# Band attention per head instead of per query block, with the bias added before the exponential

## What was changed

The items become the 8 heads. For a head, each of the 8 key blocks is multiplied with all the query blocks that see it (1 to 4 at once), into two regions of PSUM, A (the tile before, absent at t = 0) and B (the current tile), 1280 columns and 3 banks each. VectorE adds the bias to the scores, one add per key block, into float32 staging that shares the buffers `tmp`; ScalarE takes the exponential of a region at once. The value products and the row sums each gather 8 matmuls in one bank. The reciprocal becomes exp(-ln(x)) on ScalarE, here and in the memory attention. The bias is laid out with its key blocks in reverse order.

```diff
-        E = sb("E", [128, 8, 5 * 128], BF16)
+        BT = sb("BT", [128, 8, 5 * 128], BF16)
...
-        expS = sb("expS", [128, 2, 640], F32)
-        PT = sb("PT", [128, 3, 640], BF16)
-        PTm = sb("PTm", [128, 2, 2, T], BF16)
-        small = sb("small", [128, 4, 128], F32)
+        PT = sb("PT", [128, 2, 2560], BF16)
...
-            items = [(p, h) for p in range(4) for h in range(8)]
...
-            for n in range(len(items) + 1):
-                if n < len(items):
-                    att_S(n, *items[n])
-                if n >= 1:
-                    att_PV(n - 1, *items[n - 1])
+            if t > 0:
+                regA = [(prv, 3, 0, 4, 0), (prv, 2, 0, 3, 512), (prv, 0, 0, 1, 896), (prv, 1, 0, 2, 1024)]
+                rA = [-1, -2, -4, -3]
+            else:
+                regA, rA = [], []
+            regB = [(cur, 0, 0, 4, 0), (cur, 1, 1, 3, 512), (cur, 3, 3, 1, 896), (cur, 2, 2, 2, 1024)]
+            rB = [0, 1, 3, 2]
...
+            def att_S(h):
+                for (ri, base, blks, rs) in regions:
+                    for (sl, blk, plo, npr, off) in blks:
+                        mm(ps[:, base + off: base + off + 128 * npr], kT[:, sl, h, 128 * blk:128 * blk + 128],
+                           qT[:, h, 128 * plo:128 * (plo + npr)], True, True,
+                           [("kT", sl, h)] + QK_ALL(h), [("ps", 3 * ri + (off // 512))])
+
+            def att_EW(h):
+                hb = h % 2
+                for (ri, base, blks, rs) in regions:
+                    st = stg(ri)
+                    for (sl, blk, plo, npr, off), r in zip(blks, rs):
+                        kb0 = plo - r
+                        dve(lambda st=st, base=base, off=off, npr=npr, kb0=kb0: V.tensor_tensor(
+                            st[:, off:off + 128 * npr], ps[:, base + off: base + off + 128 * npr],
+                            BT[:, h, 128 * kb0:128 * (kb0 + npr)], ALU.add),
+                            [("ps", 3 * ri + (off // 512)), ("BT", h)], [("tmp", 3 * ri + i) for i in range(3)])
+                    act(PT[:, hb, 1280 * ri:1280 * ri + 1280], st[:, 0:1280], AF.Exp, stg_keys(ri), [("PT", hb, ri)])
+
+            def att_PV(h):
...
+                for which, (bk, lhs_of) in enumerate(((6, None), (7, ones1))):
+                    i = 0
+                    for (ri, base, blks, rs) in regions:
+                        for (sl, blk, plo, npr, off) in blks:
...
+                            mm(pbank(bk, 128 * plo, 128 * npr), lhsT,
+                               PT[:, hb, 1280 * ri + off:1280 * ri + off + 128 * npr],
+                               i == 0, i == nblk - 1, rk + [("PT", hb, ri)], [("ps", bk)])
+                            i += 1
+                ti = 6
+                act(tmp[:, ti, 0:T], pbank(7), AF.Ln, [("ps", 7)], [("tmp", ti)])
+                act(tmp[:, ti, 0:T], tmp[:, ti, 0:T], AF.Exp, [("tmp", ti)], [("tmp", ti)], scale=-1.0)
+                dve(lambda: V.tensor_tensor(tmp[:, ti, 0:T], tmp[:, ti, 0:T], R[:, h, :], ALU.mult),
+                    [("tmp", ti), ("R", h)], [("tmp", ti)])
+                dve(lambda: V.tensor_tensor(qT[:, h, :], pbank(6), tmp[:, ti, 0:T], ALU.mult),
+                    [("ps", 6), ("tmp", ti)], QK_ALL(h))
+
+            att_S(0)
+            for h in range(8):
+                att_EW(h)
+                if h + 1 < 8:
+                    att_S(h + 1)
+                att_PV(h)
...
-                dve(lambda: V.reciprocal(tmp[:, ti, 0:T], pbank(bd)), [("ps", bd)], [("tmp", ti)])
+                act(tmp[:, ti, 0:T], pbank(bd), AF.Ln, [("ps", bd)], [("tmp", ti)])
+                act(tmp[:, ti, 0:T], tmp[:, ti, 0:T], AF.Exp, [("tmp", ti)], [("tmp", ti)], scale=-1.0)
...
-        bt[l] = g.transpose(3, 0, 1, 2)
+        bt[l] = g.transpose(3, 0, 1, 2)[:, :, ::-1, :]
```

More of the change, by code:

```diff
@@ L393, in layer_setup @@
                 r = h % 2
-                S.dma("sp", expS[:, r, :], dr["biasT"][l, h], "bias", (), [("expS", r)])
-                act(E[:, h, :], expS[:, r, :], AF.Exp, [("expS", r)], [("E", h)])
+                sv = tmp[:, 2 * r:2 * r + 2, :].rearrange("p a b -> p (a b)")[:, 0:640]
+                sk = [("tmp", 2 * r), ("tmp", 2 * r + 1)]
+                S.dma("sp", sv, dr["biasT"][l, h], "bias", (), sk)
+                dve(lambda sv=sv, h=h: V.tensor_copy(BT[:, h, :], sv), sk, [("BT", h)])
             S.op("dve", lambda: V.memset(ucar[:], 0.0), (), ["ucar"])
@@ new lines, in tile, with stg, stg_keys, reg_banks @@
+            rB = [0, 1, 3, 2]
+            regions = []
+            if t > 0:
+                regions.append((0, 0, regA, rA))
+            regions.append((1, 1536, regB, rB))
+            QK_ALL = lambda h: [("qT", h, p) for p in range(4)]
+            def stg(ri):
+                return tmp[:, 3 * ri:3 * ri + 3, :].rearrange("p a b -> p (a b)")
+            def stg_keys(ri):
+                return [("tmp", 3 * ri + i) for i in range(3)]
+            def reg_banks(ri):
+                return [("ps", 3 * ri + i) for i in range(3)]
@@ new lines, in att_PV @@
+            def att_PV(h):
+                hb = h % 2
+                nblk = sum(len(rg[2]) for rg in regions)
+                for which, (bk, lhs_of) in enumerate(((6, None), (7, ones1))):
+                    i = 0
+                    for (ri, base, blks, rs) in regions:
+                        for (sl, blk, plo, npr, off) in blks:
+                            lhsT = vv[:, sl, blk, 128 * h:128 * h + 128] if which == 0 else ones1[:]
+                            rk = [("vv", sl, h // 2, blk // 2)] if which == 0 else ["ones1"]
+                            mm(pbank(bk, 128 * plo, 128 * npr), lhsT,
[9 more added lines that the diff above has]
+                    [("ps", 6), ("tmp", ti)], QK_ALL(h))
@@ L598, in mem_S @@
                        [("mkT", hh), ("R", 12 + hh)], [("ps", b)])
-                    act(PTm[:, pb, mb, :], pbank(b), AF.Exp, [("ps", b)], [("PTm", pb, mb)])
+                    act(PT[:, pb, 1280 * mb:1280 * mb + T], pbank(b), AF.Exp, [("ps", b)], [("PT", pb, mb)])
             def mem_PV(hh):
@@ L604, in mem_PV @@
                 for mb in range(2):
-                    mm(pbank(bo), mv[:, mb, 128 * hh:128 * hh + 128], PTm[:, pb, mb, :], mb == 0, mb == 1,
-                       [("mv", hh // 2), ("PTm", pb, mb)], [("ps", bo)])
+                    mm(pbank(bo), mv[:, mb, 128 * hh:128 * hh + 128], PT[:, pb, 1280 * mb:1280 * mb + T], mb == 0, mb == 1,
+                       [("mv", hh // 2), ("PT", pb, mb)], [("ps", bo)])
                 for mb in range(2):
-                    mm(pbank(bd), ones1[:], PTm[:, pb, mb, :], mb == 0, mb == 1,
-                       [("PTm", pb, mb), "ones1"], [("ps", bd)])
+                    mm(pbank(bd), ones1[:], PT[:, pb, 1280 * mb:1280 * mb + T], mb == 0, mb == 1,
+                       [("PT", pb, mb), "ones1"], [("ps", bd)])
                 ti = tmpi()
-                dve(lambda: V.reciprocal(tmp[:, ti, 0:T], pbank(bd)), [("ps", bd)], [("tmp", ti)])
+                act(tmp[:, ti, 0:T], pbank(bd), AF.Ln, [("ps", bd)], [("tmp", ti)])
+                act(tmp[:, ti, 0:T], tmp[:, ti, 0:T], AF.Exp, [("tmp", ti)], [("tmp", ti)], scale=-1.0)
                 dve(lambda: V.tensor_tensor(tmp[:, ti, 0:T], tmp[:, ti, 0:T], R[:, 8 + hh, :], ALU.mult),
```

## The computation

```python
def chunk_band_attention(q, k, v, q_g, k_g, rel_table):
    ...
    q = rms_norm(q, q_g) * (dh ** -0.5)
    k = rms_norm(k, k_g)
    ...
    scores = scores + relative_bias(rel_table).astype(jnp.float32)
    valid = (jnp.arange(nc)[:, None] - N_PREV + jnp.arange(N_BAND)[None, :]) >= 0
    scores = jnp.where(valid.reshape(1, 1, nc, 1, N_BAND, 1), scores, -1e30)
    p = jax.nn.softmax(scores.reshape(bsz, h, nc, CHUNK, N_BAND * CHUNK), axis=-1)
    ...
    out = jnp.einsum('bhnqk,bnkhd->bnqhd', p[:, :, :, :, 0], vp[:, 0:nc])
    for j in range(1, N_BAND):
        out = out + jnp.einsum('bhnqk,bnkhd->bnqhd', p[:, :, :, :, j], vp[:, j:j + nc])
    return out.reshape(bsz, s, h * dh)

def reference(...):
    for l in range(DEPTH):
        ...
        yb = (yb * jax.nn.silu(b_z)) @ w_branch_b[l]
        ...
        merged = (jax.nn.sigmoid(g_a + b_gate[l, 0]) * ya
                  + jax.nn.sigmoid(g_b + b_gate[l, 1]) * yb
                  + jax.nn.sigmoid(g_m + b_gate[l, 2]) * ym)
        x = x + merged @ w_out[l]
    return x
```

## The kernel as it stood

| what | value |
|---|---|
| time, median of 2 runs | 10378.34 us (10095.0 and 10661.68) |
| time of the profiled execution | 10132.69 us |
| its span, slowest core | 10131.6 us |
| spans of the 8 cores | 10068.0 to 10131.6 us |
| TensorE matmul busy | 8784.7 us (87%) |
| VectorE busy | 3364.9 us (33%) |
| ScalarE busy | 3296.2 us (33%) |
| granted TensorE clock, core 0, mean | 0.914 |
| attention items, reciprocal `small<-ps` | 512, 487.1 us on VectorE |
| attention items, `PT<-expS,E` | 512, 395.9 us on VectorE |
| TensorE idle ended by `DVE PT L567` | 444.7 us |

### Its profile

The page is one execution under the profiler, slowest core; times in us unless marked ns, Lnnn a source line. Parts: engine busy times, 40 slices in busy tenths (PEclk is TensorE's granted clock), DMA queues, the critical chain, the costliest instruction groups (busy, mean ns, idle before and its releaser), DMA issues.

```text
span 10131.6 us, 134323 instructions; the slowest of 8 cores (10068.0 to 10131.6 us)
## 1 busy us (share of the span) xinstructions
PE 8784.7 (87%) x49608; PEld 4891.2 (48%) x50216; DVE 3364.9 (33%) x5163; ACT 3296.2 (33%) x5325; POOL 291.6 (3%) x292
## 2 busy tenths in 40 slices
PE   1866688889898998989896898989989898998989
PEld 0432355445455554645553355554645555454545
DVE  1141142242524224252422424234252424325241
ACT  1221132332423434242333423334242333424232
POOL 1011001100000000000000000000000000000000
PEclk9977889989898998989898898999989898998978
DMA  9999999995252443525254352533525353453524
GB/s 149 175 155 151 194 176 199 205 164 179 108 181 95 171 162 113 179 105 183 92 177 154 113 183 104 178 130 131 181 107 180 109 183 109 147 175 111 179 86 143
DMA packets 769951, 1524.06 MB, mean 150 GB/s; under 512 B 355360, under 2 KB 617760, under 8 KB 619808
## 3 DMA queue, kind: packets, MB, share of 16 engines
q1 hardware_dynamic: 305952, 1364.42, 39.6%
q0 software_dynamic: 463360, 151.01, 17.4%
HBM read 1599.21 MB, written 218.10 MB: 179 GB/s over the span
## 4 chain that ended last, share of the span: by engine, by line
PE 74%; issue 10%; DVE 8%; DMA 4%; ACT 1%; POOL 1%; another core or an unknown queue 0%; DVEq 0%; SPq 0%; ACTq 0%; POOLq 0%
PE ps L251 74%; DVE PT L567 4%; DMA osl<-x 2%; DVE tmp L611 2%; POOL wsc L72 1%; DVE small L581 1%; DMA xs<-x 1%; ACT tmp L261 1%; DMA wb<-wsc 1%; DVE XN L347 1%; DVE small L582 0%; ACT XN L261 0%; DVE tmp L612 0%; DMA wsc<-w_branch_m 0%
## 5 line engine op out<-in xcount | busy, mean ns | idle before, releaser
L251 PE MATMUL ps<-hT,wb 128*128 128x512 bf16 (+1 forms) x24192 | 5526.1, 386 | 343.7 <-DMA wb<-wsc 204.8
L251 PEld LDWEIGHTS ps<-hT,wb 128*128 128x128 bf16 x24704 | 2446.3, 99 | 3336.7 <-issue 612.5
L261 ACT ACTIVATE tmp<-tmp 128x512 f32<-128x512 f32 (+1 forms) x2376 | 1494.4, 629 | 226.2 <-ACT tmp L261 10.4
L651 DVE TENSOR_TENSOR tmp<-tmp,ps 128x512 f32<-128x512 f32 x768 | 527.8, 688 | 2569.4 <-PE ps L251 2540.3
L261 ACT ACTIVATE tmp<-ps 128x512 f32<-128x512 f32 (+1 forms) x648 | 385.3, 595 | 2668.2 <-PE ps L251 2668.2
L261 ACT ACTIVATE tmp<-ps,dv 128x512 f32<-128x512 f32 x768 | 526.3, 685 | 1832.7 <-PE ps L251 1832.7
L251 PE MATMUL ps<-wb,R 128*128 128x256 bf16 x6144 | 776.8, 278 | 76.0 <-DMA wb<-wsc 76.0
L251 PE MATMUL ps<-PT,vv 128*128 128x128 bf16 x2400 | 312.2, 284 | 444.7 <-DVE PT L567 444.7
L251 PEld LDWEIGHTS ps<-wb,R 128*128 128x128 bf16 x6144 | 610.0, 100 | 159.1 <-issue 78.7
L261 ACT ACTIVATE expS<-ps 128x640 f32<-128x640 f32 (+4 forms) x512 | 342.0, 670 | 807.8 <-PE ps L251 663.9
L678 DVE TENSOR_TENSOR osl<-ps,osl 128x512 f32<-128x512 f32 x256 | 166.3, 687 | 1009.9 <-PE ps L251 560.6
(11 more groups left out here) (68 smaller groups left out, 4853.9 us busy)
## 6 DMA issues: line engine op xcount, KB each, us to landing
wb<-wsc SPq DMA_DIRECT2D x1096, 1024.0 KB, 5.4
wsc<-w_in POOLq DMA_DIRECT2D x128, 512.0 KB, 41.4
xs<-x SPq DMA_DIRECT2D x64, 1024.0 KB, 7.1
osl<-x SPq DMA_DIRECT2D x128, 512.0 KB, 6.1
wsc<-w_in POOLq DMA_DIRECT2D x40, 1024.0 KB, 96.2
x<-osl SPq DMA_DIRECT2D x64, 512.0 KB, 3.9
out<-osl SPq DMA_DIRECT2D x64, 512.0 KB, 3.5
wsc<-w_out POOLq DMA_DIRECT2D x16, 1024.0 KB, 79.9
```

Of the source, the lines that this page charges most:

```text
L251: S.op("pe", lambda: P.matmul(out, lhsT, rhs, start=start, stop=stop), reads, writes)
L261: S.op("act", lambda: A.activation(out, in_, func, **kw), reads, writes)
L651: dve(lambda ti=ti, by=by: V.tensor_tensor(tmp[:, ti, 0:T], tmp[:, ti, 0:T], pbank(by), ALU.mult), [("tmp", ti), ("ps", by)], [("tmp", ti)])
```

## A guess before measuring

VectorE was taken to bound the attention before. After, heads of about 12 us make 19 us more per tile, less about 5 in the memory attention: 14 x 14 us on 10,110 us, predicted 10,305 us, range 10,160 to 10,400.

## Timing with the edit

Slower: a run takes 1.1% more time than it did.

The changed kernel is slightly slower: the ratio of its time to that of before is 1.0112, with a 95% interval of 1.0081 to 1.0143. The kernel before took 10095.0 to 10132.69 us and the kernel after 10197.09 to 10219.23 us.

The account below looks back on a forecast made before the run.

Parts of the forecast that it names:

- VectorE bounds the attention: Band attention before the change: VectorE busy 36.46 of 41.00 us, a head 9.6 us, a tile's 32 items 77 us.
- The adds take about 4.5 us a head: Band attention, VectorE: eight bias adds of 2560 columns, about 3.9 us, with 0.10 us waits about 4.5 us.
- A chain closes through the multiplies: Band attention: head h's two multiplies precede the next head's adds and wait for Exp; about 12 us a head.
- the first tile of each layer: Band attention: this tile has half the columns and was said to hardly change.
- 19 x 14 = 266 us forecast: Band attention: 96 us per tile, 19 more than before, counted over 14 tiles.
- TensorE would mostly be at the half clock: Band attention: TensorE pauses some 4 us per head; a head takes 12.4 us at half clock, 10.8 at full.
- The memory attention gives back about 5 us a tile: Memory attention: 3.35 us reciprocals leave VectorE, TensorE's 3.17 us wait and another shrink, about 5 us a tile.
- The sum, +195 us or 1.9%: Whole kernel: 14 x 14 us, about 200 us on 10,110 us; predicted 10,305 us.
- The chance of 0.50 for slower by over 2%: Whole kernel: chance 0.50 of slower by over 2%, against 0.44 within 2% and 0.06 faster by over 2%.

## Afterwards

### Why the prediction was right in its mechanism and wrong in one size

The main cause of the measured time is the order of work on VectorE in the band attention, and more than half of its cost is paid back by a second part of the change. The two multiplies that close head h are issued ahead of the bias adds of head h+1, and they wait for the Exp, value products, row sums, Ln and Exp of head h. So hardly anything of two heads overlaps on VectorE: a tile's attention takes 95.5 us instead of 77.4, although VectorE's work in it fell from 70.2 to 41.1 us. With those two multiplies moved behind the next head's adds, and nothing else changed, the attention took 59.9 us and the kernel 9703.73 and 9795.08 us, where the kernel before took 10163 us on the same chip; the change as made was not run on that chip, and in the comparison on the other it took 1.0112 times as long as the kernel before. Against the 18 us lost per tile, 264 us in all, stands the reciprocal of the memory attention, which became Ln and Exp: put into the kernel before alone, this took it from 10163 to 9975 us, and the stretches of the traces give it 156 us. 264 less 156 is 108 us, or 1.1%.

The kernel before already had the order that the change gave up: on VectorE the multiply by E of item n+1 is issued ahead of the reciprocal and the two multiplies that close item n. Its trace shows it: the opening multiplies of the first two items come before the first reciprocal, at 4365.49, and that of the third item before the second reciprocal, at 4367.89.

```profile
4363.60 1.55 DVE L567 TENSOR_TENSOR PT<-expS,E 128x640 bf16<-128x640 f32 x2
...
4366.95 0.29 DVE L584 TENSOR_TENSOR qT<-ps,small 128x128 bf16<-128x128 f32 x1
4367.16 0.81 DVE L567 TENSOR_TENSOR PT<-expS,E 128x640 bf16<-128x640 f32 x1
```

The change kept the scores one head ahead on TensorE, but put the opening and the closing work of one head next to each other on VectorE.

Point by point:

- *Before, VectorE bounds the attention at 9.6 us a head, 77 us a tile.* Right: 77.4 us over five tiles.
- *The adds take about 4.5 us a head: 3.9 us of work and 0.10 us of wait for each that follows another in its region.* Right: eight adds in 4.45 us. The 3.9 us do not follow from the 0.69 us per 512 columns that was named for them, which gives 3.45 us for 2560; the shorter adds cost more per column (0.56, 0.42 and 0.29 us at 384, 256 and 128), and two of each length make the 3.9. The Trainium skill, "VectorE: DVE Perf Modes", section on the TRN2 errata, gives (N+151)/0.96 ns for a float32 `tensor_tensor` of N columns; as an estimate from that page eight adds are 3.93 us. The trace agrees for the single ones, which here read PSUM and a bfloat16 bias (0.68 to 0.69 us at 512); the half microsecond above the estimate goes to the waits between adds of one region, 0.10 us at each of six.
- *A chain closes through the multiplies: 12.4 us a head at the half clock, 10.8 at the full one, about 12 in the mean; 96 us a tile, 19 more.* Right: heads of 11.2 to 12.6 us, 95.5 us a tile, 18 more. In one head of 12.31 us of the changed kernel the terms are adds 4.45 us, Exp with its hand-over 1.4, matmuls behind it 3.5, Ln and Exp 1.3, multiplies 1.5 and hand-overs 0.2; the prediction had 4.5, 1.4, 3.2, 1.4, 1.4 and 0.5. Its 3.2 us for the matmuls does not follow from the row named for it (two of 512 columns in 1.06 us would make 3840 columns 4.0 us), and what it had too little there it had too much in the hand-overs. Over 14 tiles 18 us are about 250 us, and the first tile of each layer, taken as unchanged, loses about 6 us (72.7 against about 67), so that the total of 264 us meets the 19 x 14 = 266 us forecast.
- *TensorE would mostly be at the half clock.* Right: granted clock 0.64 in the stretch, with row sums in 2.34 us in four heads of eight, 2.03 in one and 1.25 to 1.40 in three. The Trainium skill, "TensorE: Matmul & The Clock Gate", section "Wait — 56ns, not 53.3ns?", gives 427 and 216 ns per 512 columns at 1.2 and 2.4 GHz, which is an estimate of 2.13 and 1.08 us for the 2560 columns of row sums. The trace agrees: with the scores repeated behind them, the next matmul started 2.13 or 1.08 us after the row sums did. But the half clock alone does not make the change slower: the kernel before had it too (0.61), heads with the row sums at full rate still took 11.2 to 11.4 us, above the 9.7 of before, and with the order alone changed the heads fell to 7.5 us on average, at a granted clock that rose to 0.83 with it.
- *The memory attention gives back about 5 us a tile, on 14 tiles, 70 us in all.* This is the step that failed. The 5 us priced TensorE's two waits of 3 us inside the memory attention, and those it had right: 4.7 us a tile by the traces of all tiles and cores. What the reciprocals cost behind the memory attention was put at nothing, and the runs show 5 us a tile for it; and the gain comes on all 16 tiles. In all it is about 10 us a tile, 156 us, instead of 70. The whole times bracket this: 188 us with Ln and Exp put into the kernel before alone, about 125 us by the ratios with the reciprocal alone put back. What was left out is this. With four reciprocals of 3.35 us VectorE was not done with the memory attention until over 9 us after the gate projections had begun, the next tile's normalisation waited for VectorE, the gate activations stood behind it in ScalarE's order, and TensorE stopped once more for a PSUM bank. The rows of before (timeline of core 0) had all of it:

```profile
4454.62 12.21 PE L251 MATMUL ps<-hT,wb 128*128 128x512 bf16 x47 [2.97 <-DVE R L614]
...
4463.39 0.69 DVE L614 TENSOR_TENSOR R<-ps,tmp 128x512 bf16<-128x512 f32 x1
...
4464.23 0.50 ACT L261 ACTIVATE stat<-stat 128x1 f32<-128x1 f32 x2 [14.72 <-DVE stat L343]
...
4479.98 4.95 PE L251 MATMUL ps<-hT,wb 128*128 128x512 bf16 x16 [2.80 <-ACT tmp L261]
```

  The last multiply of the memory attention comes at 4463.39, 9 us after the gate matmuls began, ScalarE waited 14.72 us, and TensorE 2.80 us at 4479.98. In the changed kernel TensorE has no gap in that stretch (24.20 us busy of 24.20). By the sums over all tiles and cores the gain is 4.7 us a tile in the memory attention, 1.5 up to the first branch product and 3.5 up to the second. In the tile shown the second of the three is clock and not waiting: up to the first branch product (11.8 us, against 10.4) TensorE was busy 11.73 us, at a granted clock of 0.86, after it had idled 3.17 and 2.97 us in the memory attention; in the changed kernel it was granted 1.00.

```profile
4454.60:4466.40 11.80, 11.73 (x46) 5.04 (x48) 10.69 (x8) 2.08 (x3) 0.00 (x0) 0.86 0.00 1
```

  Between the 156 us of the traces and the 188 us of the whole times there are some 30 us that are not located, since the kernel before was not profiled on the second chip.
- *The sum, +195 us or 1.9%.* Too high: measured 1.12% (0.81 to 1.43), about 113 us on 10,110 us. With the 266 us forecast for the attention and 156 us in place of the 70, the same sum gives 110 us. The chance of 0.50 for slower by over 2% hung on the undersized gain.

### What to carry to other kernels

Adding up an engine's work after a regrouping is not enough: follow one unit through all engines and see which of its late operations stand in front of the next unit's early ones in program order. Batching 32 small items into 8 large ones makes every hop of that chain longer, so keep the closing work of unit h behind the opening work of unit h+1 on every engine that does both; in this kernel that order was worth 35 us of 95 in each tile, and the old loop had it. And when a slow operation leaves an engine, look at the stretch behind its own: a backlog is paid for where the next stage first needs that engine.

### What the runs showed of the hardware that was not expected

- TensorE's clock can alternate from head to head in a loop whose work repeats exactly: row sums of the same 2560 columns took 2.34 us in one head and 1.25 to 1.40 us in the next. Adding 2560 columns of matmuls (1.25 to 1.33 us) in each pause raised the mean granted clock of the stretch from 0.64 to 0.72 and left the row sums at the half clock in five heads of eight; shortening the loop raised it to 0.83 without any added work.
- VectorE starts an operation that waits for nothing before the former is over, and one that waits for it only after: a 512-column multiply of 0.69 us was followed after 0.61 us by an independent add (3834.09 to 3834.70) and after 0.87 us by a dependent multiply (3833.22 to 3834.09). The adds show the same: in the kernel after, the add of 0.42 us that ends region A is followed after 0.34 us by the first of region B, which does not depend on it, while within a region each starts 0.10 us after the one before has ended. By this difference, an estimate, a needless dependence on a shared buffer, as between the adds of one region, costs about 0.2 us; no run took them out.
- A reciprocal of 512 columns took 3.35 us on VectorE, nearly five times a multiply; Ln and Exp of the same columns took 0.60 and 0.63 us on ScalarE.
